# Waits of TensorE moved to the head of a slab, and gemv columns to its end, in a two-block transformer kernel

## The chip, the cores and the metric

One Trainium2 chip, one core. The metric is the device time of one execution in microseconds (us); lower is better. Everything, from the load of the tokens to the last row of the output, lies inside it.

## The reference, cut to what matters

The reference runs two transformer blocks in float32 on 512 tokens of width 1024 (the first with 16 extra meta tokens). The change lies between the feed-forward part of the first block and the first projections of the second:

```
u = rms_norm(h, norm_ffn)                               # first block, feed-forward, D_FF = 2816
gate_ff, up_ff = split(u @ w_ffn_in)
h = h + (silu(gate_ff) * up_ff) @ w_ffn_out
x = rms_norm(h, norm_final)                             # end of the first block
mod = c @ w_ada + b_ada                                 # second block: 1 x 1024 times 1024 x 6144
shift1, scale1, gate1, shift2, scale2, gate2 = split(mod)
h = rmsnorm(x, norm1_w) * (1 + scale1) + shift1
proj = h @ w_in                                         # q_m, k_m, ..., and the gates i_pre, f_pre
...
lam = exp(sum(lam_q1 * lam_k1)) - exp(sum(lam_q2 * lam_k2)) + 0.2   # for differential attention
```

Attention, mLSTM, a recurrent branch and a mixture of 32 experts complete the two blocks; the change doesn't touch them.

## The kernel before

**Slabs.** Dense weights come in slabs of 1 MB, in the order of a list, `SLABS`. A slab of kind "W" (`ffg` gate, `ffu` up, `ffo` down of the feed-forward; `if`, `qm`, ... of the second block) is loaded by SyncE into one of three `raw` buffers. ScalarE (ACT) rounds it to `WH` (two buffers, line 916), VectorE (DVE) subtracts to get the rest, `WL` (line 1420, in `feed`), and TensorE (PE) multiplies in three passes per tile, high by high, high by low, low by high (lines 2220 to 2222 in `split3`), to keep float32 accuracy. A feed-forward slab is two groups of 24 matmuls of 128x512, one PSUM bank each. ScalarE or VectorE empties the banks. PE waits for `lo_ready` of a slab before its first matmul.

**The modulation.** A slab of kind "A" (24 of them) is a piece of `w_ada`. There is one after each `ffg` and each `ffu`, and two after `ffu` 3 and `ffu` 6, 24 in all, numbered `a0` to `a23`. PE has no slab matmuls for it. VectorE multiplies its eight chunks by the columns of c and adds them up (`ada_sums`, lines 1831 and 1833) into one of two accumulators. PE then sums over the partitions with two one-column matmuls (`ada_columns`, line 2317) into bank 6. `ada_sums` of `a[i]` waits for `ada_used` of `a[i-2]`, since both use the same accumulator. After the 24th, `modulation` (line 1842) adds the bias and sets `mod_ready`; bank 6 must be read before `ffo` group 6 writes over it.

**Order on each engine.** The order is that of the program: for each slab an engine runs `begin(s)`, its work, and `end(s)`. On VectorE `begin` of a W slab that is followed by an A slab does that A slab's sums first, then `feed(s["h"] + 1)`, the low part of the next W slab. The second A slab of a double is summed on its own after `end(s)`. On VectorE `end` of an `ffu` slab splits its two results into `FH` (ACT) and `FLo` (DVE). In before, for the first slab after a double A only (`ffg` 4 and `ffg` 7):

```
if s["n"] > 1 and SLABS[s["n"] - 2]["kind"] == "A":
    feed(s["h"] + 1)
```

so the feed stands ahead of the sums there. On PE `columns_of_pending()` issues the columns of all A slabs that the list has passed; in before it stands after the first group of each `ffg` and `ffu`, and once more at the head of `ffo` 0.

**The way into the second block.** At `begin` of `if` 0, PE sums squares (line 2614), spreads the reciprocal roots (line 2620) and issues two one-column matmuls for lambda (line 2624). VectorE writes the normed rows (`nout`, line 1575), ACT rounds them (`AH`, line 1051), VectorE takes the rest (`AL`, line 1590), eight chunks in a chain; PE takes each chunk of `if` 0 as its `n_one_lo` comes. Behind the eight roundings ACT takes the exponentials for lambda (line 1202, `lam_exps`). `if` 0 is one group of 24 matmuls. Bank 6, which holds the sums for lambda, is next written by `gates_rows` after slab `qm` 0.

Of the kernel before, what the change touches and what calls it, by code (L numbers as in the profile page):

```python
# [364 lines left out]
def build_program(nc, a, out):  # L365

    ctx = ExitStack()
    with ctx:
# [8 lines left out]
        def when(name, value):  # L377

            return S_(name), shared.get(name, (name, 0))[1] + value
# [1024 lines left out]
        def _(dve):  # L1404
# [456 lines left out]
            def begin(s, split=True):  # L1861

                name = s["name"]
                k = name[0]
                after = SLABS[s["n"] + 1:s["n"] + 2]
                if after and after[0]["kind"] == "A":

                    if s["n"] > 1 and SLABS[s["n"] - 2]["kind"] == "A":
                        feed(s["h"] + 1)
                    summed.append(after[0]["a"])  # L1870
                    ada_sums(after[0])
                if name in (("branch", 2, 1), ("wo", 0)):
                    for n in range(4 if k == "wo" else 0, KC if k == "wo" else 4):
                        dve.wait_ge(*when("m1_hi", n + 1))
                        V.scalar_tensor_tensor(AL[:, n, :], merged[:, n, :], 0.5, AH[:, n, :].bitcast(F32), ALU.mult, ALU.subtract
                                               ).then_inc(S_("m1_lo"), 1)
                if name in (("branch2", 1, 1), ("wo2", 0)):
                    for n in range(4 if k == "wo2" else 0, KC if k == "wo2" else 4):
                        dve.wait_ge(*when("m2_hi", n + 1))
                        V.scalar_tensor_tensor(AL[:, n, :], merged2(n), 0.5, AH[:, n, :].bitcast(F32), ALU.mult, ALU.subtract  # L1880
                                               ).then_inc(S_("m2_lo"), 1)
                if split:
                    feed(s["h"] + 1)
                if name == ("ffg", 0):
                    norm_apply("n_ffn", hT, col("norm_ffn", 0, 8), True)
                if name == ("ffo", 0):
                    modulation()
                if name == ("if", 0):
                    two_norms()
                    link(V.scalar_tensor_tensor(gain, scale2, 1.0, col("norm2_w_2", 0, 8), ALU.add, ALU.mult))  # L1890
                    dve.wait_ge(*when("lam_exps", 1))

                    link(V.tensor_tensor(nlam, small[:, 71:72], small[:, 70:71], ALU.subtract))
                    link(V.tensor_scalar(nlam, nlam, -0.2, None, ALU.add))
                if name == ("gate", 0, 0, 0):
                    split_outputs(0)
                if name == ("qf", 1):
                    for c in range(C1):
                        lru_scan(c)
# [309 lines left out]
        def _(pe):  # L2209
# [110 lines left out]
            def gates_rows():  # L2320
                f8 = slice(0, 8)
                pe.wait_ge(*when("if_cum", 1))
                pe.wait_ge(*when("lam_exps", 1))
                MM(bank(6)[0:4], ident[f8, 0:4], ifr[f8, 0, :], start=True, stop=False)
                MM(bank(6)[0:4], ident[f8, 4:8], ifr[f8, 3, :], start=False, stop=True)
                MM(bank(7)[0:4], ident[f8, 4:8], ifr[f8, 3, :], start=True, stop=True).then_inc(S_("if_g"), 1)
# [250 lines left out]
            def ffn_out(s):  # L2577
                i = s["name"][1]
                pe.wait_ge(*when("lo_ready", s["h"] + 1))
                wh = WH[:, s["h"] % HL, :].rearrange("p (k n) -> p k n", k=2)  # L2580
                wl = WL[:, s["h"] % RAW, :].rearrange("p (k n) -> p k n", k=2)
                for c in range(KC):
                    if i == 0 and c < 4:
                        pe.wait_ge(*when(f"bank_free{c}", BANK[("ffo", c)][1]))
                    if i == 0 and c == 6:

                        pe.wait_ge(*when("mod_ready", 1))
                    for j in range(2):
                        kk = 2 * i + j
                        if c == 0:  # L2590
                            pe.wait_ge(*when("f_lo", kk + 1))
                        ins = split3(bank(c), wh[:, j, P * c:P * c + P], wl[:, j, P * c:P * c + P], FH[:, kk, :], FL_[:, kk, :],
                                     kk == 0, kk == FC - 1)
                    if i == FC // 2 - 1:
                        ins.then_inc(S_("dense_ready"), 1)
                if i < FC // 2 - 1:
                    ins.then_inc(S_("ffo_used"), 1)

            def begin(s):

                name = s["name"]
                k = name[0]
                if name == ("ffo", 0):
                    columns_of_pending()
                if name == ("ffg", 0):
                    norm_pe("n_ffn")
                if name == ("if", 0):
                    for b in range(8):
                        pe.wait_ge(*when(f"bank_free{b}", BANK[("ffo", b)][1] + 1))

                    for n in range(KC):
                        pe.wait_ge(*when("n_fin_squared", n + 1))
                        for t in range(NB):
                            ins = MM(bank(4, 2, 2 * t), ntmp[:, n % 2, P * t:P * t + P], wsq[:, n, :], start=n == t == 0,  # L2614
                                     stop=n == KC - 1, skip_group_check=True)
                        ins.then_inc(S_("n_fin_summed"), 1)
                    for tag, b, c0 in (("n_fin", 5, 44), ("n_one", 7, 56)):
                        pe.wait_ge(*when(tag + "_rms", 1))
                        for t in range(NB):
                            ins = MM(bank(b, P, P * t), stat[:, c0 + t:c0 + t + 1].to_broadcast([P, P]), ident, start=True, stop=True)  # L2620
                        ins.then_inc(S_(tag + "_bc"), 1)
                    pe.wait_ge(*when("lam_prod", 2))
                    for j in range(2):
                        MM(bank(6, 1, j), small[0:DH, 68 + j:69 + j].to_broadcast([DH, P]), ones[0:DH, 0:1],
                           start=True, stop=True).then_inc(S_("lam_sums"), 1)
                if k == "branch2":
                    pe.wait_ge(*when("m2_ol", name[1] + 1))

            def end(s):

                name = s["name"]
                k = name[0]
                if k in ("wo", "wo2") and name[1]:
                    norm_sums("n_ffn" if k == "wo" else "n_two", 2 * name[1] - 2, 2 * name[1])
                if name == ("qm", 0):
                    gates_rows()
                if name == ("qm", 1):
                    pe.wait_ge(*when("h_final", KC))
                    gates_columns()
                if name == ("xc", 0):  # L2640
                    pe.wait_ge(*when("params", PARAMS))
                    nc.tensor.transpose(bank(5, nb), rowsB[0:nb], ident[0:nb, 0:nb]).then_inc(S_("col_b_mm"), 1)
                if name in LRU_AFTER:
                    c = LRU_AFTER.index(name)
                    pe.wait_ge(*when("stage_ready", 8))
                    pe.wait_ge(*when("bd_landed", 16 * 4))
                    pe.wait_ge(*when("conv_ready", c + 1))
                    if c:
                        pe.wait_ge(*when("lru_psum_read", c))
                    for g in range(2):  # L2650
                        for lo, hi in ((0, 512), (512, T)):
                            ins = MM(psum[:, 2048 + 1024 * g + lo:2048 + 1024 * g + hi], bd[:, g, c, :], cv[:, c, lo:hi],
                                     start=True, stop=True)
                    ins.then_inc(S_("lru_mm"), 1)
# [7 lines left out]
            for s in SLABS:  # L2662
# [37 lines left out]
                elif s["name"][0] == "ffo":  # L2700
                    begin(s)
                    ffn_out(s)
                elif not any(f[0][0]["h"] <= s["h"] <= f[-1][0]["h"] for f in FLOWS):
                    begin(s)
                    for j, _ in enumerate(pieces(s)):
                        if s["name"][0] in ("ffg", "ffu") and j == 1:
                            columns_of_pending()
                    end(s)
            norm_pe("n_two")
            pe.wait_ge(*when("router_landed", 32))  # L2710
# [121 lines left out]
```

## Time and profile before

| | |
|---|---|
| runs | 1804.85 us median of 3 (1804.56 to 1811.34) |
| profiled execution | 1804.85 us, span 1803.0 us |
| PE busy | 1649.4 us, 91% |
| DVE busy | 803.3 us, 45% |
| ACT busy | 541.7 us, 30% |
| mean granted TensorE clock | 0.956 of full |

Line numbers are those of the kernel before. The stages: feed-forward slabs from 588 us to 973 us of the span, the way into the second block to 1005 us, mLSTM and differential attention to 1420 us, the experts from 1515 us on. A matmul row gives the time from its start to the end of its last column; matmuls overlap, so the pace is read from start to start.

### The profile page before, as it was taken

To read this page: it belongs to the slowest core of one execution; us is meant where nothing else is said; L and a number is where in the kernel's file an instruction comes from. 1 tells how busy PE (TensorE), PEld (TensorE's weight loads), DVE (VectorE), ACT (ScalarE), POOL (GpSimd) and SP (SyncE) were. 2 spreads that over 40 slices of the span, in tenths; PEclk is the share of its full clock that TensorE was granted. 3 is DMA by queue.
4 is the path that set the end of the run, shared out by engine and by line. 5 is a ranking of instruction groups with operands and counts; after the bars stand their busy time and mean duration, and the time that the engine had idled before them with its cause. 6 is when DMAs were issued, how large, how long until landed. Compare 5 with 4: busy or idle time off the path is not lost.

```text
span 1803.0 us, 20227 instructions
## 1 busy us (share of the span) xinstructions
PE 1649.4 (91%) x8343; PEld 1229.9 (68%) x8343; DVE 803.3 (45%) x1325; ACT 541.7 (30%) x851; POOL 54.4 (3%) x75
## 2 busy tenths in 40 slices
PE   3999999999997899999999999999999987987782
PEld 3996777777786688888888686797678855432330
DVE  5455334444452666665222864436653543110113
ACT  5234344354432322222112423322353312110111
POOL 3000000000000000000000000000000000111100
PEclk8999999999998899999998999999999987999997
DMA  4332212222232446473222222212123724999994
GB/s 130 106 94 70 71 48 71 71 71 71 67 98 94 140 157 219 162 233 130 104 94 65 70 71 71 70 48 71 48 71 140 264 113 162 417 419 421 419 381 161
DMA packets 146256, 260.33 MB, mean 144 GB/s; under 512 B 16036, under 2 KB 120640, under 8 KB 132464
## 3 DMA queue, kind: packets, MB, share of 16 engines
q1 hardware_dynamic: 140240, 249.82, 39.3%
q0 software_dynamic: 5920, 9.16, 1.4%
q8 instruction: 68, 1.11, 0.3%
q14 instruction: 28, 0.23, 0.0%
HBM read 253.71 MB, written 14.68 MB: 149 GB/s over the span
## 4 chain that ended last, share of the span: by engine, by line
PE 84%; DVE 7%; issue 4%; ACT 2%; DMA 2%; SPq 0%; POOLq 0%; DVEq 0%; ACTq 0%
PE psum L2220 20%; PE psum L2221 19%; PE psum L2222 19%; PE psum L2783 7%; PE psum L2800 3%; PE psum L2529 1%; PE psum L2518 1%; PE psum L2501 1%; PE psum L2761 1%; PE psum L2302 1%; DVE WL L1420 1%; PE psum L2410 1%; PE psum L2614 1%; PE psum L2713 1%; ACT Sb L1012 1%
## 5 line engine op out<-in xcount | busy, mean ns | idle before, releaser
L2220 PE MATMUL psum<-AH,WH 128*128 128x512 f32 (+1 forms) x1240 | 492.6, 397 | 16.5 <-DVE AL L1466 6.0
L2221 PE MATMUL psum<-AL,WH 128*128 128x512 f32 (+1 forms) x1240 | 476.3, 384 | 0.0
L2222 PE MATMUL psum<-AH,WL 128*128 128x512 f32 (+1 forms) x1240 | 473.0, 381 | 0.0
L1420 DVE TENSOR_TENSOR WL<-raw,WH 128x2048 fp32r<-128x2048 f32 (+1 forms) x100 | 226.6, 2267 | 207.8 <-ACT WH L916 207.3
L2220 PEld LDWEIGHTS psum<-AH,WH 128*128 128x128 f32 x1240 | 236.6, 191 | 81.5 <-issue 20.1
L2222 PEld LDWEIGHTS psum<-AH,WL 128*128 128x128 f32 x1240 | 237.0, 191 | 46.9
L2221 PEld LDWEIGHTS psum<-AL,WH 128*128 128x128 f32 x1240 | 237.0, 191 | 44.4 <-issue 3.1
L916 ACT ACTIVATE WH<-raw 128x2048 fp32r<-128x2048 f32 (+1 forms) x100 | 189.0, 1890 | 148.8 <-PE psum L2222 109.9
L2783 PE MATMUL psum<-WE,XT 128*64 128x512 f32 x544 | 131.0, 636 | 28.6 <-issue 27.7
L2783 PEld LDWEIGHTS psum<-WE,XT 128*64 128x64 f32 x544 | 47.4, 147 | 110.5 <-issue 110.5
L1833 DVE SCALAR_TENSOR_TENSOR cst<-araw,pcol,cst 128x256 f32<-128x256 f32 x168 | 81.6, 485 | 6.0
L2177 DVE TENSOR_TENSOR sA<-sA,psum 128x256 f32<-128x256 f32 x17 | 7.1, 421 | 152.8 <-ACT sA L1382 152.8
L2800 PE MATMUL psum<-WE,AT 128*64 128x512 f32 x272 | 62.1, 597 | 14.2 <-issue 13.4
L2220 PE MATMUL psum<-FH,WH 128*128 128x512 f32 x176 | 68.6, 390 | 0.0
L2222 PE MATMUL psum<-FH,WL 128*128 128x512 f32 x176 | 68.5, 389 | 0.0
L2221 PE MATMUL psum<-FLo,WH 128*128 128x512 f32 x176 | 68.5, 389 | 0.0
L2220 PE MATMUL psum<-OH,WH 128*128 128x512 f32 x160 | 66.1, 413 | 0.0
L2221 PE MATMUL psum<-OL,WH 128*128 128x512 f32 x160 | 63.0, 394 | 0.0
L2222 PE MATMUL psum<-OH,WL 128*128 128x512 f32 x160 | 62.8, 392 | 0.0
L2220 PE MATMUL psum<-WH,AH 128*128 128x256 f32 (+1 forms) x208 | 59.5, 286 | 0.9 <-DVE vf L1955 0.9
L2221 PE MATMUL psum<-WL,AH 128*128 128x256 f32 (+1 forms) x208 | 59.1, 284 | 0.0
L2222 PE MATMUL psum<-WH,AL 128*128 128x256 f32 (+1 forms) x208 | 59.0, 284 | 0.0
(483 smaller groups left out, 1891.4 us busy)
## 6 DMA issues: line engine op xcount, KB each, us to landing
raw<-w_in SPq DMA_DIRECT2D x45, 1024.0 KB, 5.2
WE<-w_gate SPq DMA_DIRECT2D x34, 1024.0 KB, 20.4
WE<-w_up SPq DMA_DIRECT2D x34, 1024.0 KB, 28.7
WE<-w_down SPq DMA_DIRECT2D x34, 1024.0 KB, 28.6
araw<-w_ada SPq DMA_DIRECT2D x24, 1024.0 KB, 6.4
raw<-w_ffn_in SPq DMA_DIRECT2D x22, 1024.0 KB, 5.3
raw<-w_ffn_out SPq DMA_DIRECT2D x11, 1024.0 KB, 4.9
raw<-w_out SPq DMA_DIRECT2D x8, 1024.0 KB, 5.1
```

The costliest lines, as they stand in the source:

```text
L916: nc.scalar.activation(WH[:, fed[0] % HL, 0:w], raw[:, fed[0] % RAW, 0:w], ACT.Copy).then_inc(S_("hi_ready"), 1)
L1012: nc.scalar.activation(p, p, ACT.Exp, scale=-1.0, bias=peak, accum_out=stat[:, 20 + m % 4:21 + m % 4]).then_inc(S_("mix_exp"), 1)
L1420: V.tensor_tensor(WL[:, n, 0:w], raw[:, n, 0:w], WH[:, fed[0] % HL, 0:w].bitcast(F32), ALU.subtract).then_inc(S_("lo_ready"), 1)
L1833: ins = V.scalar_tensor_tensor(acc, w[:, c, :], col("c_2", c), acc, ALU.mult, ALU.add)
L2220: MM(dst, lh, rh, start=first, stop=False)
L2221: MM(dst, lh, rl, start=False, stop=False)
L2222: return MM(dst, ll, rh, start=False, stop=last)
L2302: ins = MM(bank(4, 1, t), sq[:, P * t:P * t + P], ones[:, 0:1], start=n == t == 0, stop=n == KC - 1, skip_group_check=True)
L2410: MM(bank(2 + 2 * (n % 2) + m, P * (i + 1)), qkd[half, 0, h, P * i:P * i + P], qkd[half, 1, h, 0:P * (i + 1)], start=True, stop=False)
L2501: made = [MM(bank(2 + m % 3, parts[m]["L"]), parts[m]["q"], parts[m]["k"], start=True, stop=parts[m]["mask"] is None) for m in (n, n + 1)]
L2783: ins = MM(bank(3)[rows], XT[:, t % 2, P * k + CAP * half:P * k + CAP * half + CAP], WE[(2 * t + half) % SLOTS][:, 0:KC * 2 * DE].rearrang ...
L2800: ins = MM(bank(4 + n)[rows], AT[:, t % 2, P * j + CAP * half:P * j + CAP * half + CAP], WE[(2 * t + half) % SLOTS][:, o:o + 512], start=j ...
```

## The change

Four places, on two engines:

- VectorE, `begin`: the early `feed` after a double A slab goes; the low part is then made after the sums, as elsewhere.
- PE, slabs `ffg` and `ffu`: the pending columns are issued at `end(s)`, after the second group, not after the first.
- PE, `ffo` 0: the wait for `mod_ready` moves from the seventh output chunk to `begin`; the waits for the free banks and for all 22 `f_lo` stand together ahead of the first matmul.
- PE, `if` 0: the wait for `lam_exps` moves from `gates_rows` (after slab `qm` 0) to the end of `begin` of `if` 0.

```diff
@@ VectorE, begin
                 if after and after[0]["kind"] == "A":
-
-                    if s["n"] > 1 and SLABS[s["n"] - 2]["kind"] == "A":
-                        feed(s["h"] + 1)
                     summed.append(after[0]["a"])
                     ada_sums(after[0])
@@ TensorE, gates_rows
                 pe.wait_ge(*when("if_cum", 1))
-                pe.wait_ge(*when("lam_exps", 1))
@@ TensorE, ffn_out
                 pe.wait_ge(*when("lo_ready", s["h"] + 1))
+                if i == 0:
+                    pe.wait_ge(*when("f_lo", FC))
+                    for c in range(4):
+                        pe.wait_ge(*when(f"bank_free{c}", BANK[("ffo", c)][1]))
...
                 for c in range(KC):
-                    if i == 0 and c < 4:
-                        pe.wait_ge(*when(f"bank_free{c}", BANK[("ffo", c)][1]))
-                    if i == 0 and c == 6:
-
-                        pe.wait_ge(*when("mod_ready", 1))
                     for j in range(2):
                         kk = 2 * i + j
-                        if c == 0:
-                            pe.wait_ge(*when("f_lo", kk + 1))
@@ TensorE, begin
                 if name == ("ffo", 0):
                     columns_of_pending()
+                    pe.wait_ge(*when("mod_ready", 1))
@@ TensorE, begin, at the end of the part for ("if", 0)
                            start=True, stop=True).then_inc(S_("lam_sums"), 1)
+                    pe.wait_ge(*when("lam_exps", 1))
@@ TensorE, end
                 k = name[0]
+                if k in ("ffg", "ffu"):
+                    columns_of_pending()
@@ TensorE, the loop over slabs
                     begin(s)
-                    for j, _ in enumerate(pieces(s)):
-                        if s["name"][0] in ("ffg", "ffu") and j == 1:
-                            columns_of_pending()
+                    for _ in pieces(s):
+                        pass
                     end(s)
```

## Rows read from the trace of the kernel before

**Rows 1.** The page: the chain that ended last, by engine.

```profile
PE 84%; DVE 7%; issue 4%; ACT 2%; DMA 2%; SPq 0%; POOLq 0%; DVEq 0%; ACTq 0%
```

**Rows 2.** Waits of PE, 575 to 1050 us: total, times, longest, in us.

```profile
PE psum L2311 <- DVE stat L1529: 13.2, 1, 13.2
...
PE psum L2220 <- DVE WL L1420: 3.1, 1, 3.1
```

**Rows 3.** PE in order of time, slab ffg 4 and the start of ffu 4.

```profile
689.50 0.40 PE L2220 MATMUL psum<-AH,WH 128*128 128x512 f32 x1
...
695.06 0.50 PE L2317 MATMUL psum<-ones,cst 128*128 128x1 f32 x4
...
701.84 0.40 PE L2220 MATMUL psum<-AH,WH 128*128 128x512 f32 x1
```

**Rows 4.** DVE in order of time, the same slabs: sums of a8, feed, a9 begins.

```profile
691.69 0.35 DVE L1831 TENSOR_SCALAR cst<-araw,pcol 128x256 f32<-128x256 f32 x1
692.07 3.61 DVE L1833 SCALAR_TENSOR_TENSOR cst<-araw,pcol,cst 128x256 f32<-128x256 f32 x7
695.60 2.28 DVE L1420 TENSOR_TENSOR WL<-raw,WH 128x2048 fp32r<-128x2048 f32 x1
697.80 0.35 DVE L1831 TENSOR_SCALAR cst<-araw,pcol 128x256 f32<-128x256 f32 x1
```

**Rows 5.** DVE in order of time, an ordinary pair of slabs (ffg 2, ffu 2).

```profile
657.41 2.29 DVE L1420 TENSOR_TENSOR WL<-raw,WH 128x2048 fp32r<-128x2048 f32 x1 [1.92 <-ACT WH L916]
660.53 0.69 DVE L1940 TENSOR_TENSOR ftmp<-ftmp,psum 128x512 f32<-128x512 f32 x1 [0.83 <-PE psum L2222]
```

**Rows 6.** PE in order of time, columns and first matmul of ffo 0.

```profile
847.12 0.50 PE L2317 MATMUL psum<-ones,cst 128*128 128x1 f32 x4
847.48 0.48 PE L2220 MATMUL psum<-AH,WH 128*128 128x512 f32 x1
...
853.50 0.49 PE L2220 MATMUL psum<-FH,WH 128*128 128x512 f32 x1
```

**Rows 7.** DVE in order of time, the same place, to the modulation.

```profile
856.53 2.29 DVE L1420 TENSOR_TENSOR WL<-raw,WH 128x2048 fp32r<-128x2048 f32 x1 [1.11 <-ACT WH L916]
858.74 0.20 DVE L1842 TENSOR_TENSOR mod<-psum,pcol 128x48 f32<-128x48 f32 x1
```

**Rows 8.** All engines in order of time, slab if 0: ACT and PE.

```profile
992.18 0.67 PE L2624 MATMUL psum<-ones,small 64*128 64x1 f32 x4
...
994.73 0.47 PE L2220 MATMUL psum<-AH,WH 128*128 128x512 f32 x1 [1.88 <-DVE AL L1590]
...
1004.66 0.17 ACT L1202 ACTIVATE small<-psum 128x2 f32<-128x2 f32 x1
...
1004.99 0.40 PE L2220 MATMUL psum<-AH,WH 128*128 128x512 f32 x1
```

**Rows 9.** Windows of 1 us: span, busy of PE, PEld, DVE, ACT, POOL, then PEclk.

```profile
588.00:589.00 1.00, 0.28 (x1) 0.31 (x2) 0.30 (x3) 0.20 (x1) 0.00 (x0) 0.50 1.10 346
...
597.00:598.00 1.00, 0.86 (x4) 0.48 (x3) 0.96 (x3) 0.25 (x2) 0.00 (x0) 1.00 0.00 0
```

**Rows 10.** The chain in order of time, expert stage: gaps and gate-and-up groups (L2783).

```profile
1515.98 9.77 PE psum L2783 x32
...
1608.28 3.44 issue
1611.72 7.09 PE psum L2783 x32
...
1624.73 4.38 issue
1629.12 9.52 PE psum L2783 x32
```

**Rows 11.** SyncE's waits, 1400 to 1800 us.

```profile
SPq L724 <- PE psum L2783: 45.5, 6, 20.3
```

**Rows 12.** Waits of PE over the whole span.

```profile
PE psum L2783 <- issue: 27.7, 10, 4.4
```

## The prediction

> **What bounds the kernel now.** I read the page's chain first: 84% of the chain that ended last is PE work [rows 1]. So PE's own order sets the end there, and any time that PE stands still is added to the span, unless something later was waiting anyway. Then I listed PE's waits around the change [rows 2]: between 575 and 1050 us the long one is 13.2 us at the norm ahead of the feed-forward, and the only one for a slab's low part is 3.1 us, behind the stage that the change touches. Then the order of time of PE and DVE around each of the four edits [rows 3 to 8], to see how long PE would wait where it doesn't now. Last, what an idle PE does to its clock [rows 9, 10], and what starts and bounds the last stage [rows 11, 12].
>
> **1. Columns at the slab's end, no early feed: ffg 4 and ffg 7.** These two edits act together. The sums of `a9` need the columns of `a7` (same accumulator). Before, PE issues these columns in the middle of ffg 4, at 695.06 us, done 0.50 us later [rows 3]; DVE is free for the sums of `a9` at 697.80 us, after the early feed, so it never waits [rows 4]. After, ffg 4 runs through: it starts at 689.50, a group of 24 takes 695.06 − 689.50 = 5.56 us [rows 3], so its second group is issued by 700.62 and the columns of `a7` are done at 701.1. DVE reached the wait at about 695.7, when the sums of `a8` were through, and stands. Then come the sums of `a9`, as long as those of `a8` (692.07 + 3.61 − 691.69 = 3.99 us), to 705.1, and only then the low part of ffu 4, 2.28 us, to 707.4 [rows 4]. PE needs it for its next matmul. In the trace ffu 4 began at 701.84 [rows 3]. Delay: 707.4 − 701.8 = 5.6 us. This already contains what the columns cost in the middle (701.84 − 695.06 − 5.56 = 1.22 us) and what they cost at the end, which lies beside DVE's work. The same pattern comes once more at ffg 7, after the second double A: **11.2 us** for both. Either edit alone would leave it out: with the early feed, the low part is ready before the sums are waited for; with the columns in the middle, the sums are not held up.
>
> Queued behind DVE's wait there: nothing but these two items, as ACT empties ffg. The sums of `a10` follow the feed, then the low part of ffg 5, 4.0 + 2.3 us after 707.4, that is 713.7, against PE's need at 707.4 + 11.3 = 718.7; hidden.
>
> **The other ffg/ffu pairs.** Here the sums in `begin` of ffu wait for the columns of an A slab that now go out at the end of ffg instead of its middle. In the pair shown the feed behind them ran from 657.41 us [rows 5]. ffg 2 ends near 654.6 (the first group of ffu 2 is done at 660.5, less 5.56 and 0.36 for columns), so the sums would start at 655.1, end at 659.1, and the feed that follows ends at 661.4 instead of 659.7. PE needs it when ffu 2 ends, near 666. About 4.5 us of cover are left, PE's second group of ffu. DVE empties the first group at 661.4 instead of 660.5; its bank is used again two slabs later. I take nothing. Were the cover gone, each of the eight pairs would cost what DVE is late.
>
> **2. ffo 0.** Before, PE goes from the last columns straight on at 853.50 [rows 6]; `mod_ready` is needed only at the seventh chunk, 36 matmuls later, and has come by then. After, PE waits for it first. The modulation is queued on DVE behind emptying ffu 10, the two `FLo` and the feed for ffo 1, which itself waits 1.11 us for ACT: it ends at 858.74 + 0.20 = 858.94 [rows 7]. That chain hangs on the last matmul of ffu 10, which comes 0.36 us earlier now, because the columns at 847.12 leave the slab's middle (they hold PE 0.36 us: 847.48 is the next matmul [rows 6]). So 858.6; delay 858.6 − 853.5 = **5.1 us**. The emptying and the `FLo` stand ahead of that feed on DVE's queue, so the waits for the banks and for all `f_lo` are over by 856.53 [rows 7], inside it.
>
> **3. if 0.** Before, PE follows the normed chunks one by one from 994.73 and begins qm 0 at 1004.99 [rows 8]. Now it waits for the exponentials, which ACT reaches only behind its eight roundings: 1004.66 + 0.17 = 1004.83 [rows 8]. Then it has all 24 matmuls ahead of it, at the pace of rows 3 5.56 us: qm 0 starts at 1010.45. Delay **5.5 us**. The overlap with the norm is lost, the wait itself is not longer than the norm. What comes next hangs on it: ACT's and DVE's gate rows, the next low part, then the convolutions. DVE does its eight final-norm instructions meanwhile, so it doesn't fall further behind. PE's later wait of 3.1 us [rows 2] is for a feed behind DVE's angles, which start from a PE result; it moves along and gives nothing back. Leaving out the wait in `gates_rows` saves nothing: it was over 11 us earlier.
>
> **Stalls in sum:** 11.2 + 5.1 + 5.5 = 21.8 us.
>
> **4. The clock.** PE will stand still four times, for about 6, 6, 5 and 12 us. After the 13.2 us before the feed-forward [rows 2] the granted clock was 0.50 (1.2 GHz) when PE resumed in the window from 588 us and 1.00 (2.4 GHz) only in that from 597 [rows 9]. In the expert stage a group of 32 took 9.52 us after a gap of 4.38 and 7.09 after one of 3.44 [rows 10]: 2.4 us more, or nothing. The first group, after PE's wait for its tokens, took 9.77, 2.7 more than 7.09 [rows 10]. So each gap costs from 0 to 2.7 us. My gaps are longer than 4.38, nearer to the rows that cost; I take 2.0 each, a little under 2.4 because the gap may end shortly before the clock rises: **8.0 us**.
>
> The Trainium skill (TensorE: Matmul & The Clock Gate, What's actually happening) holds the ramp penalty under 1% of a typical kernel's span and advises against fitting a count of cold matmuls. By that the term would be left out and the sum be 21.8 us; 1% of this span, an estimate from that page, would be 18 us as its ceiling. This trace has rows on both levels, so I keep the term.
>
> **Total.** 21.8 + 8.0 = 29.8 us. The profiled execution took 1804.85 us (span 1803.0, 1.85 around it), which is the median too: 1804.85 + 29.8 = **1834.7 us**.
>
> **Rivals.**
>
> - *Stalls without the clock's price*: the gaps end where the clock is about to rise, or it doesn't fall, as after the gap of 3.44 us [rows 10]. 1804.85 + 21.8 = 1826.7 us. Against it: two of three gaps in these rows paid, and mine are longer.
> - *The stalls cost more*: the whole of if 0 at 1.2 GHz (its 24 matmuls at twice 5.56 us, 5.6 us instead of 2.0) and 2.7 at the other three: 1804.85 + 21.8 + 5.6 + 8.1 = 1840 us. Or the cover in the ordinary pairs is thinner than I read and DVE is late by 1 us in all eight: 1843 us.
> - *One stall is missing*: if DVE's sums of `a9` were not behind the slab's end, or ACT reached the exponentials before the chunks. For 5.6 us less with its clock price, 1827; for both of ffg's, 1820 us. The order on both queues in rows 4 and 8 speaks against it.
> - *Given back in the last stage, not slower*: the expert stage waits for weights (27.7 us on PE in ten waits [rows 12]). If those loads ran on their own time, they would arrive as before while PE comes 30 us later, and up to 27.7 us of it would be absorbed: 1807 us. It decides whether SyncE's loads are released by PE's progress. They are: 45.5 us of SyncE's waits for a gate-and-up group to free a buffer [rows 11]; the stream starts only after the dense stage and moves with it. It would take hold only if that wait were for nothing but time.
>
> A gain has no mechanism: no work is removed, and the clock in these slabs is at its upper level already.
>
> **How the numbers follow.** Forecast with its own range 1829 to 1839: 0.60. Without the clock's price: 0.14. More: 0.12. A stall missing: 0.11. Given back: 0.03. The range of 8 in 10 goes from 1826, just under the stalls alone, to 1842, just over the dear clock; outside stay the missing pair, the given-back case and thin cover. What a measurement can tell from no change is about 0.5%, 9 us: from 1795.8 to 1813.9. Slower by more than that holds all but the last rival: 0.96; within it 0.03; faster 0.01.
>
> **What the profile after would show.** In PE's waits: two of about 6 us before the first matmul of ffu 4 and ffu 7, released by `WL` L1420; one of 5 us before ffo 0, released by the modulation; one of 12 us before if 0, by the exponentials, where the waits for `AL` L1590 are gone. In DVE's, idle ahead of L1831 released by L2317, in every ordinary pair for some 3 us, and nothing on PE from that. In the windows just after each stall, granted clock 0.5, up again within a few us. The dense stage after 1010 us and the experts as long as before, only later. The forecast is wrong if a stall of ffg is missing, if other ffg/ffu pairs show PE waiting for `WL`, or if the expert stage is shorter than it was.

## The result, and the profile after

The changed kernel takes 1836.89 us in the median of four runs (1835.37 to 1839.07), the kernel before 1804.7 us in the median of four. The ratio is 1.0177, 95% interval 1.0161 to 1.0195; times 1804.7 us that is 31.9 us slower (29.1 to 35.2). The forecast was 1834.7 us, slower by 29.8. The profiled execution has a span of 1833.1 us against 1803.0.

PE's waits in the stretch of the change, 575 to 1080 us, in the kernel after (columns: total, times, longest, in us):

```profile
PE psum L2217 <- DVE WL L1420: 15.0, 3, 5.9
PE psum L2308 <- DVE stat L1529: 13.2, 1, 13.2
PE psum L2217 <- ACT small L1202: 11.7, 1, 11.7
PE psum L2217 <- DVE mod L1842: 4.9, 1, 4.9
```

The lines have moved: L2220 of before is L2217 here, the columns' L2317 is L2314, the sums of squares L2614 are L2608. The first line holds the wait of 3.15 us for a low part behind the angles, which [rows 2] has too. The two other waits for `WL` are new, and so are those for the modulation and the exponentials: four new ones, as forecast. In place of the last, before had some shorter waits for the norm's chunks.

DVE in order of time around ffg 4 and ffu 4, after; it answers to [rows 4]:

```profile
699.74 0.36 DVE L1831 TENSOR_SCALAR cst<-araw,pcol 128x256 f32<-128x256 f32 x1 [5.99 <-PE psum L2314]
700.13 3.62 DVE L1833 SCALAR_TENSOR_TENSOR cst<-araw,pcol,cst 128x256 f32<-128x256 f32 x7
703.67 2.29 DVE L1420 TENSOR_TENSOR WL<-raw,WH 128x2048 fp32r<-128x2048 f32 x1
```

and PE there, with the columns of `a7` and `a8` and the first matmuls of ffu 4; it answers to [rows 3]:

```profile
699.13 0.95 PE L2314 MATMUL psum<-ones,cst 128*128 128x1 f32 x8
706.01 0.79 PE L2217 MATMUL psum<-AH,WH 128*128 128x512 f32 x1 [5.93 <-DVE WL L1420]
706.60 0.63 PE L2218 MATMUL psum<-AL,WH 128*128 128x512 f32 x1
707.03 0.63 PE L2219 MATMUL psum<-AH,WL 128*128 128x512 f32 x1
```

This is the circle: DVE stands 5.99 us for PE's columns, then PE stands 5.93 us for what DVE does behind them. From the second matmul of ffu 4 on they start 0.43 us apart; at full clock it is 0.23 (707.03 − 706.60 against 5.56 / 24). In an ordinary pair DVE waits too, and PE doesn't, as [rows 5] would have it with the columns late:

```profile
653.44 0.36 DVE L1831 TENSOR_SCALAR cst<-araw,pcol 128x256 f32<-128x256 f32 x1 [3.79 <-PE psum L2314]
653.83 3.62 DVE L1833 SCALAR_TENSOR_TENSOR cst<-araw,pcol,cst 128x256 f32<-128x256 f32 x7
657.36 2.29 DVE L1420 TENSOR_TENSOR WL<-raw,WH 128x2048 fp32r<-128x2048 f32 x1
```

DVE before ffo 0 [rows 7], and ACT and PE at if 0 [rows 8], after:

```profile
871.55 2.29 DVE L1420 TENSOR_TENSOR WL<-raw,WH 128x2048 fp32r<-128x2048 f32 x1 [1.11 <-ACT WH L916]
873.76 0.20 DVE L1842 TENSOR_TENSOR mod<-psum,pcol 128x48 f32<-128x48 f32 x1
```

```profile
1028.63 1.28 ACT L1202 ACT_TABLE_LOAD   x1
1029.92 0.17 ACT L1202 ACTIVATE small<-psum 128x2 f32<-128x2 f32 x1
...
1030.15 0.79 PE L2217 MATMUL psum<-AH,WH 128*128 128x512 f32 x1 [11.69 <-ACT small L1202]
```

**Where the time came in.** The first part of a run differs by up to 5 us between executions, so I count from a common mark: the first spreading matmul of the norm ahead of the feed-forward (588.72 us before, 587.24 after). The table gives the starts of PE's next stations from there in us, read from PE in order of time ("sums of squares" and "spreading" are the norm's matmuls ahead of if 0).

| station | before | after | later by | of it new |
|---|---|---|---|---|
| ffu 4 | 113.12 | 118.77 | 5.65 | 5.65 stall |
| ffu 7 | 183.38 | 197.60 | 14.22 | 2.9 clock behind the first stall, 5.65 stall |
| ffo 0 | 264.78 | 286.78 | 22.00 | 2.7 clock, 5.1 stall |
| sums of squares | 387.42 | 411.93 | 24.51 | 2.5 clock |
| spreading behind them | 399.75 | 426.49 | 26.74 | 2.2 (see below) |
| qm 0 | 416.27 | 449.87 | 33.60 | 5.6 stall, 1.3 clock |
| km 0 | 457.94 | 489.96 | 32.02 | −1.6 |
| first tokens of the experts | 925.05 | 957.19 | 32.14 | 0.1 |
| end | 1214.28 | 1245.86 | 31.58 | −0.6 |

The split between stall and clock at ffo 0 and if 0 leans on the filled kernel below, where the clock stays up. Stalls: 5.65 + 5.65 + 5.1 + 5.6 = 22.0 us. Clock: 2.9 + 2.7 + 2.5 + 1.3 = 9.4 us. The table is one execution of each kernel, and its 31.6 us hold the 2.2, which is not of the change, and the 1.6 and 0.6 with the other sign.

### The profile page after: what moved, and what is told of

The parts are those of the page before. It is cut to its first block, busy times and chain, and to the rows that moved or that the text cites. A ratio compares the mean times of both kernels' runs of the same rounds, so it can differ in the third digit from the quotient of the medians.

```text
span 1833.1 us, 20219 instructions
## 1 busy us (share of the span) xinstructions
PE 1655.8 (90%) x8343; PEld 1235.5 (67%) x8343; DVE 803.3 (44%) x1325; ACT 541.7 (30%) x851; POOL 54.6 (3%) x75
## 4 chain that ended last, share of the span: by engine, by line
PE 45%; DVE 4%; issue 2%; DMA 1%; ACT 0%; POOLq 0%; DVEq 0%; ACTq 0%
PE psum L2217 8%; PE psum L2218 8%; PE psum L2219 8%; PE psum L2779 7%; PE psum L2796 3%; PE psum L2757 1%; PE psum L2608 1%; PE psum L2406 1%; PE psum L2709 1%; PE psum L2426 0%; PE psum L2354 0%; PE psum L2364 0%; PE psum L2363 0%; DMA Xg<-h_rows,tok 0%; PE psum L2385 0%
## 5 line engine op out<-in xcount | busy, mean ns | idle before, releaser
L2217 PE MATMUL psum<-AH,WH 128*128 128x512 f32 (+1 forms) x1240 | 492.2, 397 | 36.4 <-DVE WL L1420 15.0
L2217 PEld LDWEIGHTS psum<-AH,WH 128*128 128x128 f32 x1240 | 237.2, 191 | 99.2 <-issue 18.2
L2217 PE MATMUL psum<-FH,WH 128*128 128x512 f32 x176 | 69.7, 396 | 4.9 <-DVE mod L1842 4.9
L2217 PE MATMUL psum<-OH,WH 128*128 128x512 f32 x160 | 66.1, 413 | 0.0
L2217 PE MATMUL psum<-WH,AH 128*128 128x256 f32 (+1 forms) x208 | 59.6, 286 | 1.0 <-DVE vf L1952 1.0
```

The source lines that it names most:

```text
L2217: MM(dst, lh, rh, start=first, stop=False)
```

## The experiments

All are edits of the kernel before or of the changed kernel; "before" is timed beside each on the same chip, and microseconds are the ratio's distance from 1 times that median.

**Does the pair cost only together?** Three kernels: the columns alone, the missing feed alone, both.

```diff
# the columns alone
+                if k in ("ffg", "ffu"):          # end(s), and out of the slab's middle
+                    columns_of_pending()
# the feed alone
-                    if s["n"] > 1 and SLABS[s["n"] - 2]["kind"] == "A":
-                        feed(s["h"] + 1)
```

> The kernel before with one edit: the columns at the end of each ffg and ffu, the early feed kept. Theory (the two edits cost only together): the low part of ffu 4 and ffu 7 is made before the sums that wait for the columns, so PE waits nowhere in the feed-forward: 1804.7 us, within 2 us. DVE still stands some 3 us ahead of its sums in every ordinary pair, hidden behind the second group of ffu. Rival (the late columns cost by themselves, 5.6 us and a slow clock at two slabs, or a thin cover in eight pairs): 1813 to 1822 us.

> The kernel before with one edit: the early feed is gone, the columns stay in the slab's middle. Theory: the sums of a9 start right behind those of a8, at 695.7, since the columns of a7 are just done; they end at 699.7 and the low part of ffu 4 at 702.0, against PE's need at 701.8: 0.2 us twice, so 1804.7 to 1805.5 us. Rival (the early feed alone carries the gain): 1813 to 1822 us.

> The kernel before with both edits, columns at the slab's end and no early feed, and nothing else of the change. Theory: two stalls of PE with a delay of 5.65 us each, as in the profile after, and 2.9 and 2.7 us of matmuls at 1.2 GHz behind them: 1804.7 + 11.3 + 5.6 = 1821.6 us, and more than the sum of the two single edits by some 16 us. Rival (edits add up): the sum of what the two single edits cost.

Measured: columns alone 1.0007 (0.9993 to 1.002), feed alone 0.9992 (0.9977 to 1.0007), the pair 1.0104 (1.008 to 1.0128), 18.8 us (14.4 to 23.1), where 16.9 were expected. So the edits don't add up: each alone shows no cost, with less than 4 us possible by its interval, and both together 19. DVE in order of time shows why. With the columns late but the early feed kept:

```profile
694.21 2.28 DVE L1420 TENSOR_TENSOR WL<-raw,WH 128x2048 fp32r<-128x2048 f32 x1
700.28 0.35 DVE L1831 TENSOR_SCALAR cst<-araw,pcol 128x256 f32<-128x256 f32 x1 [3.79 <-PE psum L2317]
```

The wait is there, 3.79 us, but what PE needs next, the first of these lines, was made before it. And without the early feed, the columns in the middle:

```profile
695.00 0.36 DVE L1831 TENSOR_SCALAR cst<-araw,pcol 128x256 f32<-128x256 f32 x1
695.39 3.62 DVE L1833 SCALAR_TENSOR_TENSOR cst<-araw,pcol,cst 128x256 f32<-128x256 f32 x7
698.93 2.28 DVE L1420 TENSOR_TENSOR WL<-raw,WH 128x2048 fp32r<-128x2048 f32 x1
```

No wait ahead of the sums, and the low part is there when ffg 4 ends. The first kernel also settles the ordinary pairs: DVE waits ten times for the columns, 37.9 us in all, PE not once for a low part from 600 to 830 us. In the pair's profile ffu 4 starts at 118.76 and ffu 7 at 197.03 from the mark, against 118.77 and 197.60 in the changed kernel: the same stall, and 2.3 us of slow clock behind the first in place of 2.9.

**Is the slow clock the stall's own price?** The pair again, and PE has something to do in its gap.

```diff
                 if k in ("ffg", "ffu"):
                     columns_of_pending()
+                if name in (("ffg", 4), ("ffg", 7)):      # 24 matmuls into bank 7, read by nobody
+                    fill(7, AH[:, 0, 0:P], AH[:, 0, :], 24)
```

> The pair again, and PE issues 24 extra matmuls of 128x512 behind the columns of ffg 4 and ffg 7, whose results nobody reads, into a bank that is free: about 5.6 us of PE work in each gap of 5.9 us. Theory (the clock's price comes from PE standing still): the delays of 5.65 us stay, the granted clock stays at 1.00, the first 24 matmuls of ffu 4 take 5.6 us again: 5.6 us less than the pair, 1816.0 us. Rival (the slow matmuls behind a stall have another cause, such as the transfers or DVE beside them): as the pair, 1821.6 us. If the fill lengthens the stall, over 1822 us.

Measured: 1.0071 (1.0047 to 1.0095), 12.8 us over before, 6.0 less than the unfilled pair; 5.6 was forecast. The two intervals overlap, the profiles are plainer: ffo 0 starts 276.27 us from the mark, 280.91 in the pair, so 4.6 us of the 6.0 are seen. Windows of 3 us with the granted clock (the number ahead of the last two), the changed kernel:

```profile
705.00:708.00 3.00, 1.99 (x5) 1.61 (x6) 2.86 (x6) 0.00 (x0) 0.00 (x0) 0.50 0.96 322
708.00:711.00 3.00, 3.00 (x9) 2.32 (x8) 2.89 (x5) 0.00 (x0) 0.00 (x0) 0.50 1.09 347
711.00:714.00 3.00, 3.00 (x12) 2.38 (x11) 1.06 (x1) 0.00 (x0) 0.00 (x0) 0.80 1.03 336
714.00:717.00 3.00, 3.00 (x14) 2.42 (x13) 0.69 (x1) 0.63 (x1) 0.00 (x0) 1.00 0.11 35
```

and the filled pair, whose slab starts at 708.63 us:

```profile
705.00:708.00 3.00, 3.00 (x15) 2.38 (x13) 2.93 (x4) 1.39 (x1) 0.00 (x0) 1.00 0.16 29
708.00:711.00 3.00, 2.64 (x12) 1.96 (x11) 2.82 (x7) 0.00 (x0) 0.00 (x0) 1.00 1.02 348
711.00:714.00 3.00, 3.00 (x15) 2.43 (x14) 2.93 (x4) 0.00 (x0) 0.00 (x0) 1.00 1.08 338
```

Same delay of ffu 4 (118.78 us from the mark), like transfers and DVE work beside it (DMA share 0.96 to 1.09 in the first three rows of the one, 1.02 and 1.08 in the last two of the other), but the clock stays at 1.00 and ffu 7 starts at 194.78, not 197.03 or 197.60. So the transfers and DVE's work aren't the cause; PE standing still is.

**ffo 0.** Its edits alone, and of these only the waits for banks and `f_lo` (the later waits that they stand in for go, which the cut leaves out):

```diff
                 pe.wait_ge(*when("lo_ready", s["h"] + 1))
+                if i == 0:                        # in both
+                    pe.wait_ge(*when("f_lo", FC))
+                    for c in range(4):
+                        pe.wait_ge(*when(f"bank_free{c}", BANK[("ffo", c)][1]))
...
                     columns_of_pending()
+                    pe.wait_ge(*when("mod_ready", 1))   # in the first only
...
```

> The kernel before with the change's edits at ffo 0 alone: the wait for the modulation at the slab's beginning, the waits for banks and for all f_lo ahead of the first matmul. Theory: PE stands 5.4 us before ffo 0 (the columns of a22 still lie in the middle of ffu 10, so 0.36 more than in the profile after would show), and about 2.5 us of slow clock behind it: 1804.7 + 5.4 + 2.5 = 1812.6 us. Rival without the clock's price: 1810.1 us. Rival (later slack gives it back): 1805 us.

> The kernel before with only the waits for banks and for all 22 f_lo ahead of ffo 0; the wait for the modulation stays at the seventh chunk. Theory: the last FLo ends 1.9 us after ffo 0 could start, so a delay of about 1.9 us, and so short a gap leaves the clock where it is: 1806.6 us. Rival (any gap costs the clock its 2 to 3 us): 1809 us. Shows how much of the delay at ffo 0 is the modulation's: with it 5 us, without it 2.

Measured: 1.0047 (1.0031 to 1.0062) for both, 8.5 us, where 7.9 were expected. Its profile has one wait of 5.3 us for the modulation, ffo 0 later by 5.5 us, and 1.6 us of slow clock behind it (124.23 us from ffo 0 to the sums of squares, 122.64 before), less than the 2.5 of the changed kernel. For the `f_lo` waits alone 1.0027 (1.0016 to 1.0039), 4.9 us, and this stall in its profile:

```profile
PE psum L2220 <- DVE FLo L1996: 1.9, 1, 1.9
```

The profile shows ffo 0 later by 2.0 us and the slabs behind it at full pace (122.62 us from ffo 0 to the sums), while the median is 4.9 up, where 2 was expected. That execution was the fastest of its twelve. So I ran it again, and once more with the gap filled:

> The same kernel as the one with only the waits for banks and all f_lo ahead of ffo 0, whose median was 4.9 us over before though its profile showed a stall of 1.9 us and no slow clock behind it. Theory (the gap sometimes takes the clock down, not in that execution): again about 1808.5 us in the median, and in this profile, if it is a slower execution, granted clock 0.5 behind the gap. Rival (the first median was high by chance): 1805.7 us.

> The same again with 8 extra matmuls of 128x512 in the gap of 1.9 us, results read by nobody. Theory (what the median shows above 2.0 us is clock): 1803.7 + 2.0 = 1805.7 us, 3 us less than unfilled. Rival (something else than the clock): as unfilled, 1808.7 us.

Measured: again 1.0016 (1.0001 to 1.003), 2.9 us; filled 1.0006 (0.9993 to 1.0018), 1.1 us. Both new profiles have the same 2.0 us and the clock up behind ffo 0. The two unfilled medians, 4.9 us (2.9 to 7.0) and 2.9 us (0.2 to 5.4), overlap, and so do the unfilled and the filled one. The second unfilled profile is again of the fastest execution, so whether the slower ones lose clock there or the first median was high by chance stays open. Neither profile of an unfilled gap of 1.9 us shows the clock down behind it.

**if 0.** Its wait alone, and with 40 extra matmuls in the gap:

```diff
                            start=True, stop=True).then_inc(S_("lam_sums"), 1)
+                    pe.wait_ge(*when("lo_ready", s["h"] + 1))   # these three in the second only
+                    wf = WH[:, s["h"] % HL, :]
+                    fill(1, wf[:, 0:P], wf[:, 0:512], 40)
+                    pe.wait_ge(*when("lam_exps", 1))
```

> The kernel before with the wait for the exponentials at the head of if 0 alone. Theory: the 24 matmuls of if 0 no longer overlap the norm's chunks, 5.5 us, and some of them run at 1.2 GHz, 1.3 us in the profile after: 1811.5 us. Rival (the stage behind takes it back, since DVE has slack there): 1805 to 1807 us. Rival (all 24 at 1.2 GHz): 1815 us.

> The kernel before with the wait for the exponentials at the head of if 0, and 40 extra matmuls of 128x512 in the gap of 11.7 us. Unfilled it cost 10.3 us in the ratio, where 6.8 was expected. Theory (5.6 us are the lost overlap, the rest clock, more than the one profile shows): 1803.7 + 5.6 = 1809.3 us. Rival (the lost overlap costs more than 5.6, in the stage behind): 1812 us or more.

Measured: 1.0057 (1.0043 to 1.0071), 10.3 us (7.8 to 12.8), more than the 6.8 expected; filled 1.0038 (1.0025 to 1.0051), 6.9 us (4.5 to 9.2), where 5.6 was expected. The rival that the stage behind takes it back is out; that the lost overlap costs more than 5.6 us in the stage behind, 8.3 us or more in all, lies within the filled kernel's interval and is not. In the unfilled profile if 0 takes 7.15 us from its first matmul to qm 0, filled 5.67; so 1.5 of the difference is seen as clock. The profiled unfilled execution was the fastest of its five and ends 7.9 us late; where the slower ones lost their further 2 or 3 us no profile shows.

The three parts, 18.8 + 8.5 + 10.3 = 37.6 us, come to more than the whole, 31.9, but by no more than their intervals allow together. By the stations of the profiles they are 16.1 + 7.1 + 7.1 = 30.3 us, against 31.4 of stalls and clock in the changed kernel.

**All four gaps filled in the changed kernel.**

> The changed kernel with extra matmuls of 128x512 in PE's four gaps, whose results nobody reads: 24 behind the columns of ffg 4 and of ffg 7, 20 before ffo 0, 40 before if 0. Theory (21.8 us of the loss are stalls, 9.5 us clock behind them): the stalls stay, the clock's part goes: 1836.9 - 9.5 = 1827.4 us. Rival (the clock's part has another cause): 1836.9 us. If the fill itself runs at 1.2 GHz before if 0 it outlasts the wait there, and some us more remain.

Measured: 1827.04 us (1825.16 to 1828.48), 1827.4 was forecast; 1.0125 (1.0108 to 1.0142), 22.5 us over before (19.5 to 25.6): the stalls alone, 22.0 by the table. Its waits for `WL`, 600 to 1060 us, and for the modulation are down to

```profile
PE psum L2217 <- DVE WL L1420: 0.7, 2, 0.4
PE psum L2217 <- DVE mod L1842: 0.2, 1, 0.2
```

and yet its stations are late by as much as the stalls: ffu 7 at 194.75, ffo 0 at 281.28, 5.1 us of it at ffo 0, and if 0 5.67 us. Filling a gap doesn't shorten it, it only keeps the pace behind it. The rest of the loss, 31.9 − 22.5 = 9.4 us, is the clock's. Both terms are known to some 3 us, so that it agrees with the table's 9.4 to the tenth is chance; the difference by itself says 5 to 14.

**A try at a version faster than both.** In the kernel before PE is busy in the sums of squares ahead of if 0, and the clock is down all the same. The chain in order of time, before, then the kernel with only the columns late, which has no new stall on PE up to there either:

```profile
976.14 11.57 PE psum L2614 x64
```

```profile
974.51 13.80 PE psum L2614 x64
```

The 2.2 us between them come and go without any edit ahead of them: the kernels with edits at if 0 alone, behind the sums, have 13.7 and 13.8 us too. This is the 2.2 in the table. With extra wide matmuls in between I hoped to keep the clock up:

```diff
+                    pe.wait_ge(*when("lo_ready", s["h"] + 1))
+                    wf = WH[:, s["h"] % HL, :]
                     for n in range(KC):
+                        fill(1, wf[:, 0:P], wf[:, 0:512], 2)
                         pe.wait_ge(*when("n_fin_squared", n + 1))
...
+                    fill(1, wf[:, 0:P], wf[:, 0:512], 4)
```

> The kernel before with 20 extra matmuls of 128x512 among the 64 two-column matmuls that sum the squares ahead of if 0 (two per chunk, four behind), where the trace shows 0.5 of the clock. A try at a version faster than both. Theory (the engine's low activity there takes the clock down, so that the sums and the 16 spreading matmuls behind them run at half speed, 12.3 to 14.6 and 3.8 us): the spreading falls from 3.8 to 1.9 us, the sums to about 10 us: 1.9 + 2.3 to 4.5 us less, 1800 us, and less spread. Rival (the extra matmuls cost what they bring, 20 of 0.23 us): 1803.7 us.

Measured: 1.0033 (1.002 to 1.0047), 6.0 us slower: a miss. The chain shows two of the extra matmuls at 1.06 us, half speed, and eight of the narrow ones at 1.50, 12.1 us for all 64, between the 11.57 and the 13.80 above:

```profile
975.11 1.06 PE psum L2579 x2
976.17 1.50 PE psum L2621 x8
```

Its granted clock was 0.52 over the 22 us from 973 us on. The extra matmuls didn't bring it up; 18 of them added 9.3 us to the chain, and the spreading behind took 3.19 us where 1.9 was forecast and 3.79 is usual. No kernel here beats the one before.

## Why the prediction was right, and which term it had too small

1. *The pair at ffg 4 and ffg 7*: 5.6 us each was forecast, 5.65 measured. That neither edit costs anything by itself was shown by the two single kernels, to within their intervals, and by their profiles, in which PE waits for no low part there.
2. *The ordinary pairs hidden*: shown. DVE waits 3.8 us in them, 42.3 us in ten waits with the two long ones, PE not at all; the kernel with late columns alone is no slower.
3. *ffo 0*: 5.1 forecast, 5.1 measured, and 2 of them would have come from the `f_lo` waits without the modulation.
4. *if 0*: 5.5 forecast, 5.6 in two profiles of filled kernels; the medians of the kernels with this edit alone came out higher, 6.9 and 10.3 us. The wait is 11.7 us long, half of it stood in the norm's shadow before.
5. *The clock*: the mechanism held, the term was too small. It was 2.0 us a gap, 8.0 in all; the changed kernel's profile shows 2.9, 2.7, 2.5 and 1.3, 9.4 in all. The three gaps of 5 to 6 us each cost more there than 2.0, and than the 2.4 after the gap of 4.38 us [rows 10]; the long one before if 0 cost less. The price of one gap is not a constant, though: behind the same gaps the pair's profile has 2.3 and 2.5 us, that of ffo 0's edits 1.6. The figure of 2.0 was a judgement between 0 and 2.7, and that it came so near in the sum is in part luck. What the four new gaps cost in clock, 9.4 of 1833 us, lies under the 1% that the Trainium skill (TensorE: Matmul & The Clock Gate, What's actually happening) gives for the ramp penalty of a whole kernel; what all the slow stretches of this kernel cost no run here shows. But it was 30% of what the change did, and leaving it out would have missed by about 10 us.
6. *The rivals*: nothing is given back in the last stage (32.1 us late at its start, 31.6 at its end). Stalls without the clock's price are what the filled kernel shows, 22.5 us. The row behind the last rival [rows 12] names no releaser ("issue"); that these ten waits are for weights was read into it.

The sum came out 2 us low, against an interval of 3 us on either side: 1.4 from the clock, the rest below what these runs tell apart.

## What to carry to other kernels

Two waits that are each covered can uncover one another: draw, for each pair of engines, what the waiting instruction holds up behind it on its own queue, and who needs that next. An engine's queue should make what the bound engine needs next before it waits for that engine's by-products. And price a new stall of TensorE by the delay that it adds plus the slow matmuls behind it: here 1.6 to 2.9 us behind gaps of 4.9 to 5.9 us, 1.3 to 1.5 behind one of 11.7, nothing in two profiles behind one of 1.9. These are rows of one kernel; whether another pays the same is to be read in its own trace.

## What the runs showed that I had not expected

Ahead of if 0 PE is busy without a break and still at half clock: 64 matmuls of two columns took 11.57 us in the profile before and 13.80 in others. The windows over them, before and changed:

```profile
977.00:988.00 11.00, 10.70 (x58) 10.61 (x57) 1.04 (x3) 5.06 (x7) 0.00 (x0) 0.58 0.16 54
1000.00:1012.00 12.00, 12.00 (x58) 12.00 (x58) 0.91 (x2) 5.06 (x7) 0.00 (x0) 0.50 0.16 57
```

The difference is when the clock fell. Before, it was at 0.95 from 976 to 979 us, where 24 of the 64 ran, and at 0.50 from 979 on; in the changed kernel it was at 0.50 all through. PE had stood still for 2.7 us just ahead of the sums, so what took the clock down isn't told apart here; that it stayed down for 9 us and more of unbroken narrow matmuls is shown, and so a PE that is busy is not always a PE at full clock.

It also means that a single execution carries some 2 us of such luck per stage, or more: the pair's profile, the slowest of its five executions, lost 4.9 us more than before between km 0 and the experts (472.0 against 467.1 us) where nothing was changed. With effects of 2 us, the median of many runs and the station table of one profile have to be read together.
